# A Hawk/HGRN2 decoder block: four heads to a mask, and work moved between VectorE, ScalarE and GpSimd

## The chip, the cores and the metric

The kernel runs on all 8 cores of one Trainium2 chip. Each core takes two of the 16 sequences and works alone. The metric is the device time of the slowest core in microseconds, as the median of the runs.

## What is computed

One block with two parallel branches on a residual stream of 16 x 2048 x 1024 in float32. The input is normalised and projected to eight groups of 1024 columns. Branch A is a convolution, two block-diagonal gates and a linear recurrence. Branch B is chunked linear attention with a decay per channel, normalised per head and gated. The branches are gated, added and projected out. The part that the change touches most is branch B:

```python
att = jnp.where(causal, jnp.einsum('nbhtd,nbhsd->nbhts', q_in, k_in), 0.0)
o_intra = jnp.einsum('nbhts,nbhsv->nbhtv', att, v)
...
def step(state, inp):
    qc, kc, vc, dc = inp
    o = jnp.einsum('bhtd,bhdv->bhtv', qc, state)
    state = state * dc[..., None] + jnp.einsum('bhsd,bhsv->bhdv', kc, vc)
    return state, o
...
o = rms_norm(o, hg_norm_g[l]).reshape(bsz, s, HG_WIDTH).astype(x.dtype)
yb = o * jax.nn.silu(gb)
out_b = yb @ proj_b[l]
```

## The kernel before

A core works through eight tiles of 512 tokens, four per sequence. A tile goes through eleven projections in the order of the list `WORDER` (L354): xa, ga, gma, gb, i, q, f, pa, gmb, pb, wo. Each multiplies by a 1024 x 1024 bf16 weight in 64 matmuls of 512 columns. `proj_fm` (L386) and `proj_tm` (L398) make eight groups of eight matmuls; each group fills one PSUM bank, and a consumer function empties it. Four banks rotate for all uses (`next_ps`, L310). Weights stay in two buffers WS; `next_w` (L377) issues the load of the next projection when the present one begins in program order. These loads stand in GpSimd's queue. In the first tile they read float32 from the inputs and cast (L369), and SyncE writes a bf16 copy to memory (L371); later tiles load that copy (L374).

There is no scheduler. `emit` appends an operation to the list of its engine and notes the earlier operations that wrote or read its buffers; each engine runs its list in order and waits on semaphores for what was noted. Two writes of one buffer by the same engine also wait for each other, except on TensorE. So the order of the calls in the source is the order on each engine.

Branch A: the convolution runs on VectorE (L460, L463) as xa's consumer. The casts to bf16 (`cast_xc`, L456) are ScalarE's, after ga. After gma come the block-diagonal gates (L483 to L490), an Exp (A1, L495) and a VectorE pass (L498). Then gb (Silu on ScalarE, L502), A2 (Ln, L507), i (a cast on VectorE, L511), A3 (Exp, L517), and on VectorE two products and a scan per channel group (L520 to L524), and YA (L528) after all eight.

Branch B: after q, f, pa and gmb, 32 transposes (L599) prepare the keys, and the head loop works on four chunks of 128 tokens with eight heads each. Per head TensorE makes the attention product (L624), VectorE masks it into one of four ATT buffers (L628), TensorE adds two products into PO, the masked one (L640) and one with the state copy SBF (L642), and a third for the state update (L645), which VectorE applies (L647). The attention product runs two heads ahead within a chunk. After four heads ScalarE squares them, one instruction a head with an accumulated sum (L651), and VectorE makes the next SBF (L607). `stats` (L657) turns the sums into a factor by Ln and Exp (L662, L664), and VectorE multiplies PO by it into ONB (L666). `trans` (L670) transposes ONB (L676), and VectorE multiplies by the gain and the gate SGB into YB (L678), which pb reads. The last lines of the loop set the order:

```python
            heads(0, 0)
            heads(0, 1)
            for n in range(1, 4):
                heads(n, 0)
                stats(n - 1)
                heads(n, 1)
                trans(n - 1)
            stats(3)
            trans(3)
```

PO has two buffers (chunk parity), ONB and YB one each.

## Time and profile before

| what | value |
|---|---|
| median of 2 runs | 1952.41 us (1950.52 to 1954.3) |
| the profiled execution | 1944.55 us |
| its span, slowest core | 1942.9 us |
| spans of the eight cores | 1932.2 to 1942.9 us |
| mean granted TensorE clock of the cores | 0.870 to 0.873 |
| one steady tile (fourth, start of xa to start of the next xa) | 770.23 to 1002.92 us |

The span runs from the first to the last instruction of the slowest core, core 3. An instruction's idle time before it is how long its engine did nothing until it began, and the releaser is what ended that. PE is TensorE, DVE VectorE, ACT ScalarE, POOL GpSimd, SP SyncE. R and Q stand for the large buffers of tiles in float32 and bf16, PS for the rotating PSUM banks.

### The profile page before, as it was taken

How to read it: one execution, taken by the hardware profiler on the slowest of the kernel's cores; microseconds unless marked ns; L12 is line 12 of the kernel's file. 1: busy time of each engine (PE TensorE's matmuls, PEld its weight loads, DVE VectorE, ACT ScalarE, POOL GpSimd, SP SyncE). 2: the span in 40 equal slices, each digit the busy share in tenths (PEclk: the TensorE clock that was granted, in tenths of full speed). 3: DMA queues.
4: the chain of work that ended last, by engine and by line, in shares of the span. 5: the costliest groups of instructions: out<-in, count | busy, mean ns of one | idle time of the engine just before them, and what ended most of it. 6: DMA issues, size and time to landing. Idle time of an engine off the chain costs nothing.

```text
span 1942.9 us, 24804 instructions; the slowest of 8 cores (1932.2 to 1942.9 us)
## 1 busy us (share of the span) xinstructions
PE 1548.7 (80%) x7552; PEld 722.5 (37%) x7552; DVE 1092.8 (56%) x1916; ACT 1016.3 (52%) x2063; POOL 52.0 (3%) x94
## 2 busy tenths in 40 slices
PE   2796868997789958899589985899778996788956
PEld 1332433343333434333333433334333343333332
DVE  1426666276652964548654576627766186553864
ACT  3374533756257563566526573376624846257551
POOL 0000000000000000000000000000000000000000
PEclk9898869997799968999599995999879997899968
DMA  9999935342152412533135330434214332143311
GB/s 201 179 190 192 212 91 190 129 158 88 44 211 92 167 50 87 187 117 130 45 122 181 130 131 1 170 134 167 94 41 177 130 130 88 53 164 117 144 45 44
DMA packets 33407, 243.99 MB, mean 126 GB/s; under 512 B 2048, under 2 KB 2176, under 8 KB 22016
## 3 DMA queue, kind: packets, MB, share of 16 engines
q0 software_dynamic: 22816, 185.08, 30.0%
q1 hardware_dynamic: 10464, 57.33, 8.8%
q8 instruction: 65, 1.06, 0.2%
q14 instruction: 62, 0.51, 0.1%
HBM read 226.15 MB, written 39.85 MB: 137 GB/s over the span
## 4 chain that ended last, share of the span: by engine, by line
PE 60%; ACT 17%; issue 10%; DMA 7%; DVE 5%; DVEq 0%; ACTq 0%; POOL 0%; POOLq 0%; SPq 0%
PE PS L394 41%; PE PS L405 11%; DMA WS<-w_in 6%; ACT SQJ L651 2%; PE PO L640 2%; ACT R L495 2%; ACT R L542 2%; DVE XT L721 1%; ACT Q L582 1%; PE PS L624 1%; PE PS L645 1%; PE PS L676 1%; PE PO L642 1%; ACT SQJ L714 1%; DVE ATT L628 1%
## 5 line engine op out<-in xcount | busy, mean ns | idle before, releaser
L394 PE MATMUL PS<-HT,WS 128*128 128x512 bf16 x3584 | 832.1, 395 | 113.4 <-ACT R L459 38.9
L394 PEld LDWEIGHTS PS<-HT,WS 128*128 128x128 bf16 x3584 | 357.8, 101 | 582.5 <-issue 203.1
L640 PE MATMUL PO<-R,ATT 128*128 128x128 bf16 x256 | 72.3, 282 | 126.1 <-DVE ATT L628 126.1
L498 DVE SCALAR_TENSOR_TENSOR R<-R 128x512 f32<-128x512 f32 x64 | 39.8, 692 | 221.2 <-ACT R L495 221.2
L651 ACT ACTIVATE SQJ<-PO 128x128 bf16<-128x128 f32 x256 | 71.1, 278 | 165.5 <-PE PO L642 75.6
L463 DVE SCALAR_TENSOR_TENSOR R<-R,PAR 128x512 f32<-128x512 f32 x192 | 144.2, 751 | 20.7 <-DVE R L463 0.5
L443 ACT ACTIVATE HT<-PS,PAR 128x512 bf16<-128x512 bf16 x64 | 37.9, 703 | 205.5 <-PE PS L441 205.5
L394 PE MATMUL PS<-R,WS 128*128 128x512 bf16 x512 | 126.3, 413 | 12.9 <-DVE R L678 12.9
L394 PE MATMUL PS<-Q,WS 128*128 128x512 bf16 x512 | 114.2, 382 | 22.6 <-DVE Q L550 13.0
L511 DVE CAST R<-PS 128x512 bf16<-128x512 f32 x64 | 44.3, 692 | 146.5 <-PE PS L405 146.5
L405 PE MATMUL PS<-WS,Q 128*128 128x512 bf16 x512 | 112.8, 379 | 0.0
L405 PE MATMUL PS<-WS,HT 128*128 128x512 bf16 x512 | 111.8, 379 | 0.0
L545 DVE TENSOR_TENSOR_SCAN R<-ONES,R 128x512 f32<-128x512 f32 x64 | 75.4, 1210 | 38.6 <-ACT R L542 38.6
L647 DVE SCALAR_TENSOR_TENSOR TST<-TST,SM,PS 128x128 f32<-128x128 f32 x256 | 87.6, 342 | 16.3 <-PE PS L624 11.5
L628 DVE TENSOR_TENSOR ATT<-PS,MSK 128x128 bf16<-128x128 f32 x256 | 68.4, 283 | 42.6 <-PE PS L624 42.5
L459 ACT ACTIVATE R<-PS 128x512 f32<-128x512 f32 x64 | 36.0, 600 | 99.8 <-PE PS L394 63.7
L524 DVE TENSOR_TENSOR_SCAN R<-R,HST 128x512 f32<-128x512 f32 x64 | 82.1, 1283 | 6.7
L394 PEld LDWEIGHTS PS<-R,WS 128*128 128x128 bf16 x512 | 53.1, 105 | 84.3 <-issue 34.2
L374 POOL DMA_DIRECT2D WS<-wbf x77 | 41.0, 532 | 1583.5 <-PE PS L394 776.8
L640 PEld LDWEIGHTS PO<-R,ATT 128*128 128x128 bf16 x256 | 28.8, 113 | 145.3 <-issue 144.5
L394 PEld LDWEIGHTS PS<-Q,WS 128*128 128x128 bf16 x512 | 49.1, 98 | 86.6 <-issue 33.7
L721 DVE SCALAR_TENSOR_TENSOR XT<-XT,SMALL,FNG 128x1024 f32<-128x1024 f32 x32 | 39.0, 1280 | 69.6 <-ACT SMALL L718 69.6
(106 smaller groups left out, 2147.7 us busy)
## 6 DMA issues: line engine op xcount, KB each, us to landing
WS<-wbf POOLq DMA_DIRECT2D x77, 2048.0 KB, 8.8
wbf<-WS SPq DMA_DIRECT2D x11, 2048.0 KB, 14.0
XT<-x SPq DMA_DIRECT2D x8, 2048.0 KB, 15.2
WS<-w_in POOLq DMA_DIRECT2D x8, 2048.0 KB, 27.7
y<-XT SPq DMA_DIRECT2D x8, 2048.0 KB, 7.4
WS<-proj_a POOLq DMA_DIRECT2D x1, 2048.0 KB, 25.0
WS<-proj_b POOLq DMA_DIRECT2D x1, 2048.0 KB, 24.6
WS<-w_out POOLq DMA_DIRECT2D x1, 2048.0 KB, 27.9
```

What stands on the lines that cost most here:

```text
L374: P.emit("pool", lambda e, s=s, k=k: e.dma_start(out=WS[s][:, :, :].rearrange("p k n -> p (k n)"), in_=dram["wbf"][k]), reads=[b_WBF[k]], ...
L394: P.emit("pe", lambda e, W=W, ps=ps, k=k, m=m: e.matmul(ps[:, :], W[:, k, m * 128:(m + 1) * 128], src(k), start=(k == 0), stop=(k == 7)), ...
L405: P.emit("pe", lambda e, W=W, ps=ps, k=k, j=j, half=half: e.matmul(ps[:, :], src(k, j), W[:, k, half * 512:(half + 1) * 512], start=(k == ...
L463: P.emit("dve", lambda e, k=k: e.scalar_tensor_tensor(XC.ap(m), XA.ap(m, k, k + TT), par(P_CW + 8 * k + m), XC.ap(m), ALU.mult, ALU.add), ...
L511: P.emit("dve", lambda e: e.tensor_copy(VV.ap(j, half * 512, half * 512 + 512), ps[:, :]), reads=[bps], writes=VV.b(j, half * 512, half * ...
L524: P.emit("dve", lambda e, m=m: e.tensor_tensor_scan(MM.ap(m), AA.ap(m), XC.ap(m), HST[:, m:m + 1], ALU.mult, ALU.add), reads=AA.b(m) + XC. ...
L545: P.emit("dve", lambda e: e.tensor_tensor_scan(BB.ap(hd), ONES[:, 0:1].to_broadcast([128, TT]), SS.ap(hd), 0.0, ALU.mult, ALU.add), reads= ...
L628: P.emit("dve", lambda e: e.tensor_tensor(ATT[ai][:, :], ps_a[:, 0:128], MSK[:, :], ALU.mult), reads=[bps_a, b_MSK], writes=[b_ATT[ai]])
L640: P.emit("pe", lambda e, ai=ai, hs=hs: e.matmul(POn[:, hs], ATT[ai][:, :], VV.ap(n, hs.start, hs.stop), start=True, stop=False), reads=[b_ ...
L647: P.emit("dve", lambda e, ps_k=ps_k, hd=hd, gcol=gcols[hd]: e.scalar_tensor_tensor(TST[:, hd, :], TST[:, hd, :], gcol, ps_k[:, 0:128], ALU ...
L651: P.emit("act", lambda e, h2=h2: e.activation(SQJ[:, h2 * 128:(h2 + 1) * 128], POn[:, h2 * 128:(h2 + 1) * 128], AF.Square, accum_out=SMALL ...
L721: P.emit("dve", lambda e, j=j: e.scalar_tensor_tensor(XTt[:, j, :], XTt[:, j, :], SMALL[:, 48 + j:49 + j], FNG[:, :], ALU.mult, ALU.mult), ...
```

## The change

In the head loop the four heads of a half now share one PSUM bank and one mask instruction into one of two buffers ATT4, and this group runs one half ahead, across chunks too. The squares of a chunk are one ScalarE instruction, followed by a sum on VectorE. The normalised output ONB is made by eight scaled copies on ScalarE. The transposed output is scaled by the gain on ScalarE, and GpSimd multiplies it by the gate. Outside the head loop, i comes ahead of gb, `cast_xc` moves to VectorE, and YA is computed within the recurrence's loop. A2 then stands between i and A3, and gb after the recurrence.

```diff
-        ATT = [sb("ATT%d" % i, [128, 128], BF16) for i in range(4)]
+        ATT4 = [sb("ATT4_%d" % i, [128, 4, 128], BF16) for i in range(2)]
...
-            WORDER = ["xa", "ga", "gma", "gb", "i", "q", "f", "pa", "gmb", "pb", "wo"]
+            WORDER = ["xa", "ga", "gma", "i", "gb", "q", "f", "pa", "gmb", "pb", "wo"]
...
             def cast_xc(m):
-                P.emit("act", lambda e: e.activation(XCb.ap(m), XC.ap(m), AF.Copy), reads=XC.b(m), writes=XCb.b(m))
+                P.emit("dve", lambda e: e.tensor_copy(XCb.ap(m), XC.ap(m)), reads=XC.b(m), writes=XCb.b(m))
...
-            def cons_gb(m, ps, bps):
-                P.emit("act", lambda e: e.activation(SGB.ap(m), ps[:, :], AF.Silu), reads=[bps], writes=SGB.b(m))
-            proj_fm("gb", hsrc, hbuf, cons_gb)
+            def cons_v(j, half, ps, bps):
+                P.emit("dve", lambda e: e.tensor_copy(VV.ap(j, half * 512, half * 512 + 512), ps[:, :]),
+                       reads=[bps], writes=VV.b(j, half * 512, half * 512 + 512))
+            proj_tm("i", hsrc_tm, hbuf, cons_v)
...
-            P.emit("dve", lambda e: e.tensor_copy(HST[:, :], MM.ap3()[:, :, TT - 1]), reads=MM.ball(), writes=[b_HST])
-            for m in range(8):
                 P.emit("dve", lambda e, m=m: e.tensor_tensor(YA.ap(m), MM.ap(m), SG.ap(m), ALU.mult),
                        reads=MM.b(m) + SG.b(m), writes=YA.b(m))
+            P.emit("dve", lambda e: e.tensor_copy(HST[:, :], MM.ap3()[:, :, TT - 1]), reads=MM.ball(), writes=[b_HST])
+
+            def cons_gb(m, ps, bps):
+                P.emit("act", lambda e: e.activation(SGB.ap(m), ps[:, :], AF.Silu), reads=[bps], writes=SGB.b(m))
+            proj_fm("gb", hsrc, hbuf, cons_gb)
...
+            def att_group(n, half):
+                P.lab = "heads%d" % n
+                ps_a, bps_a = next_ps()
+                for hh in range(4):
+                    hd = half * 4 + hh
+                    P.emit("pe", lambda e, hh=hh, hd=hd: e.matmul(ps_a[:, hh * 128:(hh + 1) * 128], KT.ap(hd, n * 128, (n + 1) * 128), QT.ap(hd, n * 128, (n + 1) * 128), start=True, stop=True),
+                           reads=KT.b(hd) + QT.b(hd), writes=[bps_a])
+                gi = att_rr[0] % 2
+                att_rr[0] += 1
+                P.emit("dve", lambda e: e.tensor_tensor(ATT4[gi][:, :, :], ps_a[:, :].rearrange("p (h t) -> p h t", h=4),
+                                                        MSK[:, :].unsqueeze(1).to_broadcast([128, 4, 128]), ALU.mult),
+                       reads=[bps_a, b_MSK], writes=[b_ATT4[gi]])
+                pend_att[(n, half)] = gi
...
+                    att_group(0, 0)
+                nxt = (n, 1) if half == 0 else (n + 1, 0)
+                if nxt[0] < 4:
+                    att_group(*nxt)
...
-                    if hd in (3, 7):
-                        for h2 in range(hd - 3, hd + 1):
-                            P.emit("act", lambda e, h2=h2: e.activation(SQJ[:, h2 * 128:(h2 + 1) * 128], POn[:, h2 * 128:(h2 + 1) * 128], AF.Square,
-                                                                        accum_out=SMALL[:, smc + h2:smc + h2 + 1]),
-                                   reads=[b_POn[hd // 4]], writes=[b_SQJ, b_sm])
-                        if n + 1 < 4:
-                            emit_sbf(n + 1, hd // 4)
+                if n + 1 < 4:
+                    emit_sbf(n + 1, half)
 
             def stats(n):
...
+                P.emit("act", lambda e: e.activation(SQJ[:, :], POn[:, :], AF.Square), reads=b_POn, writes=[b_SQJ])
+                P.emit("dve", lambda e: e.reduce_sum(SMALL[:, smc:smc + 8], SQJ[:, :].rearrange("p (h v) -> p h v", h=8), axis=AX.X),
+                       reads=[b_SQJ], writes=[b_sm])
...
-                P.emit("dve", lambda e: e.tensor_tensor(ONB[:, :].rearrange("p (h v) -> p h v", h=8), POn[:, :].rearrange("p (h v) -> p h v", h=8),
-                                                        SMALL[:, smc + 16:smc + 24].unsqueeze(2).to_broadcast([128, 8, 128]), ALU.mult),
-                       reads=b_POn + [b_sm], writes=[b_ONB])
+                for hd in range(8):
+                    hs = slice(hd * 128, (hd + 1) * 128)
+                    P.emit("act", lambda e, hd=hd, hs=hs: e.activation(ONB[:, hs], POn[:, hs], AF.Copy, scale=SMALL[:, smc + 16 + hd:smc + 17 + hd]),
+                           reads=[b_POn[hd // 4], b_sm], writes=[b_ONB])
 
             def trans(n):
...
-                P.emit("dve", lambda e, cs=cs, ptb=ptb: e.scalar_tensor_tensor(YB.ap3(cs.start, cs.stop), ptb[:, :].rearrange("p (h t) -> p h t", h=8), par(P_HG),
-                                                                              SGB.ap3(cs.start, cs.stop), ALU.mult, ALU.mult),
-                       reads=[bpt, b_PAR] + SGB.ball(), writes=YB.ball())
+                P.emit("act", lambda e, cs=cs, ptb=ptb: e.activation(YB.ap3(cs.start, cs.stop), ptb[:, :].rearrange("p (h t) -> p h t", h=8), AF.Copy, scale=par(P_HG)),
+                       reads=[bpt, b_PAR], writes=YB.ball())
+                P.emit("pool", lambda e, cs=cs: e.tensor_tensor(YB.ap3(cs.start, cs.stop), YB.ap3(cs.start, cs.stop), SGB.ap3(cs.start, cs.stop), ALU.mult),
+                       reads=YB.ball() + SGB.ball(), writes=YB.ball())
```

ScalarE, the head loop of a tile from the copies of the transposed keys (L601) on; before:

```order
L601 ACTIVATE R<-PS 128x512 x8
L651 ACTIVATE SQJ,SMALL<-PO 128x128 x12
L662 ACTIVATE SMALL<-SMALL 128x8
L664 ACTIVATE SMALL<-SMALL 128x8
L651 ACTIVATE SQJ,SMALL<-PO 128x128 x8
L662 ACTIVATE SMALL<-SMALL 128x8
L664 ACTIVATE SMALL<-SMALL 128x8
```

The same place after the change (the copies of the keys are now L602, the squares L659, the copies into ONB L668, the transposed output L679):

```order
L602 ACTIVATE R<-PS 128x512 x8
L659 ACTIVATE SQJ<-PO 128x1024
L662 ACTIVATE SMALL<-SMALL 128x8
L664 ACTIVATE SMALL<-SMALL 128x8
L668 ACTIVATE ONB<-PO,SMALL 128x128 x8
L679 ACTIVATE R<-PS,PAR 128x8x128
L659 ACTIVATE SQJ<-PO 128x1024
```

The squares of chunk 1 stood ahead of the Ln of chunk 0; now they stand behind its transposed output.

VectorE, from the SBF pass of one half of the heads over the next half, before:

```order
L607 TENSOR_TENSOR SBF<-TST,SM 128x512
L666 TENSOR_TENSOR ONB<-PO,SMALL 128x1024
L628 TENSOR_TENSOR ATT<-PS,MSK 128x128
L647 SCALAR_TENSOR_TENSOR TST<-TST,SM,PS 128x128
L628 TENSOR_TENSOR ATT<-PS,MSK 128x128
L647 SCALAR_TENSOR_TENSOR TST<-TST,SM,PS 128x128 x3
L607 TENSOR_TENSOR SBF<-TST,SM 128x512
L678 SCALAR_TENSOR_TENSOR R<-PS,PAR,R 128x8x128
```

The same stretch after the change (mask L622, update L649, SBF L608, the new sum L660):

```order
L608 TENSOR_TENSOR SBF<-TST,SM 128x512
L660 TENSOR_REDUCE SMALL<-SQJ 128x8
L622 TENSOR_TENSOR ATT_0<-PS,MSK 128x512
L649 SCALAR_TENSOR_TENSOR TST<-TST,SM,PS 128x128 x4
L608 TENSOR_TENSOR SBF<-TST,SM 128x512
```

The sum has the place of the pass into ONB, one mask that of four, and the pass into YB is gone.

GpSimd, the first tile's last weight loads and what follows (the difference):

```order
 L369 DMA WS<-proj_b 128x8x1024
+L681 TENSOR_TENSOR R<-R 128x8x128 x4
 L369 DMA WS<-w_out 128x8x1024
-L374 DMA WS<-wbf 128x8192 x77
+L374 DMA WS<-wbf 128x8192 x10
```

The four multiplies of a tile stand between its load for pb and its load for wo.

## Rows read from the trace of the kernel before

**Rows 1.** The page's part 1: busy us, share of the span, instructions, by engine.
```profile
PE 1548.7 (80%) x7552; PEld 722.5 (37%) x7552; DVE 1092.8 (56%) x1916; ACT 1016.3 (52%) x2063; POOL 52.0 (3%) x94
```

**Rows 2.** Instructions by line, whole run: xcount, busy us, mean ns, idle before, releasers.
```profile
L640 PE MATMUL PO<-R,ATT 128*128 128x128 bf16 x256 | 72.3, 282 | 126.1 <-DVE ATT L628 126.1
...
L676 PE MATMUL PS<-IDB,ONB 128*128 128x128 bf16 x256 | 33.5, 311 | 24.8 <-DVE ONB L666 24.8
```

**Rows 3.** TensorE in order of time, fourth tile: start us, us, instruction, idle before.
```profile
839.36 8.75 PE L394 MATMUL PS<-HT,WS 128*128 128x512 bf16 x32 [2.64 <-ACT R L502]
...
943.94 1.06 PE L676 MATMUL PS<-IDB,ONB 128*128 128x128 bf16 x8
...
948.59 0.31 PE L645 MATMUL PS<-R 128*128 128x128 bf16 x1
...
953.54 1.06 PE L676 MATMUL PS<-IDB,ONB 128*128 128x128 bf16 x8
...
963.16 1.06 PE L676 MATMUL PS<-IDB,ONB 128*128 128x128 bf16 x8
...
967.25 1.01 PE L676 MATMUL PS<-IDB,ONB 128*128 128x128 bf16 x8 [3.03 <-DVE ONB L666]
...
969.87 15.66 PE L394 MATMUL PS<-R,WS 128*128 128x512 bf16 x64 [1.61 <-DVE R L678]
```

**Rows 4.** VectorE in order of time, the same tile and columns.
```profile
833.13 4.97 DVE L498 SCALAR_TENSOR_TENSOR R<-R 128x512 f32<-128x512 f32 x8 [25.64 <-ACT R L495]
...
929.20 0.29 DVE L628 TENSOR_TENSOR ATT<-PS,MSK 128x128 bf16<-128x128 f32 x1 [4.90 <-PE PS L624]
...
949.01 0.35 DVE L647 SCALAR_TENSOR_TENSOR TST<-TST,SM,PS 128x128 f32<-128x128 f32 x1
...
949.46 0.69 DVE L607 TENSOR_TENSOR SBF<-TST,SM 128x512 bf16<-128x512 f32 x1
```

**Rows 5.** Instructions by line, ScalarE's, columns as in rows 2.
```profile
L651 ACT ACTIVATE SQJ<-PO 128x128 bf16<-128x128 f32 x256 | 71.1, 278 | 165.5 <-PE PO L642 75.6 <-PE PS L645 70.0 <-PE PO L640 2.0
...
L485 ACT ACTIVATE Q<-PS,PAR 128x512 bf16<-128x512 f32 x64 | 47.3, 740 | 0.0
...
L502 ACT ACTIVATE R<-PS 128x512 bf16<-128x512 f32 x64 | 38.2, 597 | 37.1 <-PE PS L394 34.3
...
L443 ACT ACTIVATE HT<-PS,PAR 128x512 bf16<-128x512 bf16 x64 | 37.9, 703 | 205.5 <-PE PS L441 205.5
...
L714 ACT ACTIVATE SQJ<-XT 128x1024 bf16<-128x1024 f32 x32 | 34.2, 1068 | 32.9 <-DVE XT L706 31.0
```

**Rows 6.** Instructions by line, VectorE's, columns as in rows 2.
```profile
L647 DVE SCALAR_TENSOR_TENSOR TST<-TST,SM,PS 128x128 f32<-128x128 f32 x256 | 87.6, 342 | 16.3 <-PE PS L624 11.5 <-PE PS L676 0.5 <-PE PO L642 0.3
...
L524 DVE TENSOR_TENSOR_SCAN R<-R,HST 128x512 f32<-128x512 f32 x64 | 82.1, 1283 | 6.7
...
L666 DVE TENSOR_TENSOR ONB<-PO,SMALL 128x1024 bf16<-128x1024 f32 x32 | 39.2, 1224 | 46.5 <-ACT SMALL L664 46.5
...
L432 DVE TENSOR_SCALAR Q<-XT,SMALL 128x1024 bf16<-128x1024 f32 x32 | 21.9, 748 | 17.3 <-ACT SMALL L429 17.3
```

**Rows 7.** ScalarE in order of time, fourth tile, columns as in rows 3.
```profile
939.74 1.28 ACT L662 ACT_TABLE_LOAD   x1
...
965.20 0.21 ACT L662 ACTIVATE SMALL<-SMALL 128x8 f32<-128x8 f32 x1
...
965.50 0.21 ACT L664 ACTIVATE SMALL<-SMALL 128x8 f32<-128x8 f32 x1
```

**Rows 8.** Instructions by line, memsets of one column on two engines.
```profile
L199 POOL MEMSET const-float32-1.0<- 128x1 f32 x1 | 0.1, 98 | 0.0
...
L330 DVE MEMSET ONES<- 128x1 f32 x1 | 0.1, 59 | 0.0
```

**Rows 9.** The page's part 6: loads into WS, engine, xcount, KB, us to landing.
```profile
WS<-wbf POOLq DMA_DIRECT2D x77, 2048.0 KB, 8.8
...
WS<-w_out POOLq DMA_DIRECT2D x1, 2048.0 KB, 27.9
```

More of the change, by code:

```diff
@@ L261, in _build @@
         b_SBF = [Buf("SBF%d" % h) for h in range(8)]
-        b_ATT = [Buf("ATT%d" % i) for i in range(4)]
+        b_ATT4 = [Buf("ATT4_%d" % i) for i in range(2)]
         b_ONB = Buf("ONB")
@@ L508, in front @@
                        reads=MM.b(m), writes=MM.b(m))
-            def cons_v(j, half, ps, bps):
-                P.emit("dve", lambda e: e.tensor_copy(VV.ap(j, half * 512, half * 512 + 512), ps[:, :]),
-                       reads=[bps], writes=VV.b(j, half * 512, half * 512 + 512))
-            proj_tm("i", hsrc_tm, hbuf, cons_v)
             P.lab = "A3"
@@ L614, in heads @@
                 POn, b_POn = PO[n % 2], b_PO[n % 2]
-                smc = 64 + 24 * (n % 2)
-                b_sm = b_SMhg2[n % 2]
                 gcols = [SM2[:, 32 + hd * 4 + n:33 + hd * 4 + n] for hd in range(8)]
@@ L620, in heads @@
                     emit_sbf(0, 1)
-                def emit_att(hd):
-                    ps_a, bps_a = next_ps()
-                    P.emit("pe", lambda e: e.matmul(ps_a[:, 0:128], KT.ap(hd, n * 128, (n + 1) * 128), QT.ap(hd, n * 128, (n + 1) * 128), start=True, stop=True),
-                           reads=KT.b(hd) + QT.b(hd), writes=[bps_a])
-                    ai = att_rr[0] % 4
-                    att_rr[0] += 1
-                    P.emit("dve", lambda e: e.tensor_tensor(ATT[ai][:, :], ps_a[:, 0:128], MSK[:, :], ALU.mult),
-                           reads=[bps_a, b_MSK], writes=[b_ATT[ai]])
-                    return ai
-                if half == 0:
-                    pend_att.clear()
-                    pend_att[0] = emit_att(0)
-                    pend_att[1] = emit_att(1)
+                    att_group(0, 0)
+                nxt = (n, 1) if half == 0 else (n + 1, 0)
+                if nxt[0] < 4:
+                    att_group(*nxt)
+                P.lab = "heads%d" % n
+                gi = pend_att.pop((n, half))
                 for hd in range(half * 4, half * 4 + 4):
                     hs = slice(hd * 128, (hd + 1) * 128)
-                    if hd + 2 < 8:
-                        pend_att[hd + 2] = emit_att(hd + 2)
-                    ai = pend_att[hd]
-                    P.emit("pe", lambda e, ai=ai, hs=hs: e.matmul(POn[:, hs], ATT[ai][:, :], VV.ap(n, hs.start, hs.stop), start=True, stop=False),
-                           reads=[b_ATT[ai]] + VV.b(n), writes=[b_POn[hd // 4]])
+                    P.emit("pe", lambda e, hd=hd, hs=hs: e.matmul(POn[:, hs], ATT4[gi][:, hd % 4, :], VV.ap(n, hs.start, hs.stop), start=True, stop=False),
+                           reads=[b_ATT4[gi]] + VV.b(n), writes=[b_POn[hd // 4]])
                     P.emit("pe", lambda e, hd=hd, hs=hs: e.matmul(POn[:, hs], QT.ap(hd, n * 128, (n + 1) * 128), SBF[:, hd, :], start=False, stop=True),
```

## The prediction

> **What bounds the kernel now.** I read the page's busy shares first: TensorE is busy for 80% of the span and no other engine for more than 56% [rows 1], so the question is where TensorE waits. The instructions grouped by line say it: the product L640 waited 126.1 us for the mask L628, and the transposes L676 waited 24.8 us for the normalised output L666 [rows 2]. Both lie in the head loop. Then I read one steady tile, the fourth of eight, in order of time. The transposes of its four chunks start at 943.94, 953.54, 963.16 and 967.25 us, and the next projection (pb) at 969.87 [rows 3]. So a chunk costs 9.6 us, which the last one does not pay in full. The reader should see that the eight transposes of a chunk take 1.06 us, so matmuls of 128 columns follow each other every 0.107 us ((1.06 - 0.31) / 7): the 40 of a chunk are about 4.3 us of work in 9.6 us. The rest is waiting on a chain through ScalarE and VectorE. What the change is worth is what it does to that chain.
>
> **The chain after the change.** TensorE's program still has the transposes of chunk n-1 ahead of the products of chunk n+1. ScalarE's becomes Square(n), Ln, Exp, eight scaled copies, then the transposed output of the same chunk, then Square(n+1). On VectorE the new sum over squares stands behind the state updates and the SBF pass of the following chunk's first half. I follow the chain from the start of one set of transposes to the next.
>
> Up to that sum there are two paths. By ScalarE: the transposes and a handover 1.19 (1.06 and 0.13; between L645's end and L647's start lie 0.11 [rows 3, 4], and I use 0.15 for later handovers), the transposed output 1.17, Square 1.07, less an overlap of 0.08, and a handover: 3.5. The 1.17 is L443, a scaled copy of 512 elements at 0.703, and the 0.47 that 512 more cost between L502 and L714; the Square is L714 [rows 5]. By TensorE and VectorE: eight transposes 0.85 to the last one's issue, four attention products and twelve others 1.71, then 0.42 from the last L645 to its L647, 0.45 to the SBF pass and 0.62 for that: 4.0. PSUM has four rotating banks; after the change the third state product of a half reuses the bank that the transposes filled and ScalarE has yet to empty, which by the figures above adds 0.4. The 0.42 and 0.45 are differences between the starts of L645, L647 and L607; 0.62 is one of eight L498 passes in 4.97 us, where a single pass of this size takes 0.69, so passes overlap by some 0.08 [rows 3, 4]. So 4.4 where an SBF pass follows, 3.7 where only the updates do, 3.5 where no products are left.
>
> From the sum on all is serial. The sum is a new operation on 1024 elements: L432 reads 1024 in 0.748, L666 in 1.224, and the scan L524 takes 1.283 for 512 [rows 6]. I take 1.22, because L432 has one plain input and reduces nothing, and keep 0.75 and 1.28 as ends. (The Trainium skill, VectorE: DVE Perf Modes, The perf-mode tier table, gives tensor_reduce only the plain rate of one element a cycle. By that the lower end falls away; by L432's row the whole would be 4 x 0.47 x 8 = 15 us less. No row here shows a reduce.)
>
> Then a handover, Ln and Exp at 0.30 each from start to start [rows 7], and the eight copies. L651 gives 0.278 for 128 elements. The per-partition scale adds 0.106 (L443 against L502) [rows 5], and since every copy waits for the one before it (all eight write the one buffer ONB), the 0.095 between the end of Ln and the start of Exp comes on top [rows 7]: 0.48 each, 3.83 for eight. Ends: 0.373 without the scale's cost (2.98), 0.516 with L485's 0.143 for it (4.13). With the handovers the serial part is 1.22 + 0.15 + 0.60 + 3.73 + 0.15 = 5.85.
>
> Chunk to chunk that gives 4.4 + 5.85 = 10.25, then 9.55 and 9.35: **29.15 us** from the first transposes to the last, against 967.25 - 943.94 = 23.3 now. The last chunk, cheap now, then pays in full: its Square comes whole and behind the transposed output, and the copies are ScalarE's.
>
> Ahead of the first transposes VectorE makes four wide masks and three SBF passes at 0.62 and twelve updates at 0.26 (L647 less the overlap), with 0.2 more where an SBF pass waits for an update, from about 929.5 (the first mask, now at 929.20, then waits for four products): to 937.5 [rows 4, 6]. Sum, table load of 1.28, Ln, Exp, copies and handovers bring the first transposes to 944.6, 0.7 later than now [rows 7]. What the wide mask saves (0.62 for four instead of four small ones) is inside this; it buys nothing, because TensorE then waits for the transposes' input instead.
>
> Behind the last transposes (944.63 + 29.15 = 973.78) stand 1.19, the copy 1.17, a handover, GpSimd's multiply and another handover. GpSimd has no such row. From below, 0.748 (L432); from above, the scan's 2.5 ns per element, 2.57 [rows 6]. The only work that both engines do is a memset of one column, 98 ns on GpSimd and 59 on VectorE [rows 8]; that ratio on L666's 1.224 is 2.0, which I take. (The Trainium skill, GPSIMD Engine Reference, section 3.1, has 4497 ns for a two-input pass of 2048 elements. Half of that, 2.25, as an estimate, would add 0.25 x 8 = 2 us to the sum.) pb then starts at 978.4 instead of 969.87: **+8.6 us a tile**.
>
> **The other edits.** Projection i ahead of gb: its fifth group needs a bank that VectorE's first cast empties, and that cast stands behind the L498 passes, which end at 838.10 [rows 4]. TensorE resumes at about 838.85 instead of 839.36 [rows 3]: -0.5 a tile. The recurrence and YA then run some 14 us (one projection) earlier, under gb and q, and nobody waits for them. The XCb casts on VectorE fall into its idle 25.64 us ahead of L498 [rows 4], and their reader, the gate stage, starts only when gma ends: nothing. If that cover were gone, they would cost 8 x 0.62 = 5 us a tile at most.
>
> GpSimd's queue also issues the weight loads, and the load of wo now stands behind the four multiplies, so it starts with pb. In steady tiles it lands in 8.8 us, under pb's 15.66: hidden, with 6.9 us to spare [rows 3, 9]. In the first tile it is the float32 load, 27.9 to landing while other loads ran [rows 9]. Ends: no wait (as short as the bf16 load) and 12.2; I take 24 for the load alone, since it is nearer to its own row, so a wait of **8 us**, once.
>
> **The sum.** 8 x (8.6 - 0.5) + 8 = 72.8 us. On the profiled execution (1944.55; span 1942.9) that is 2017. That execution lies 7.9 us under the median of 1952.41, on which the sum would be 2025; I say 2021. With the low ends (copies 2.98, sum 0.75, multiply 0.75, no wait for wo) a tile loses 8.6 - 5.3 - 1.25 - 0.5 = 1.55, and the time is 1957; with the high ends 10.1, and 12 once: 2038, or 2045 on the median.
>
> **Rivals.** First, not slower: the copies do not pay for each other. If they followed at 0.2 us (0.278 less an overlap like VectorE's), eight would take 1.6; that takes 2.23 x 4 = 8.9 us from each tile, so 8 x (8.6 - 8.9 - 0.5) + 8 = 2 us, and the time stays at 1946 to 1954. For it: L651's own 0.278. Against: Exp starts 0.095 after Ln's end, and the copies are chained alike. It decides below 0.35 us a copy, where the loss is 39 us, 2%. (The Trainium skill, ScalarE: Activation LUTs, What ACT_TABLE_LOAD costs, has back-to-back activations overlap by about 93 ns, and a pointer operand add as much. By that a copy would take 0.278 and the whole 1966; L651's row agrees in size, but it has no such chain of copies.) Second, faster: the 126 us of mask waits go and nothing takes their place; with half of it saved, 1882. Against it stands TensorE's order, in which the transposes wait for the longer chain. Third, slower yet: GpSimd's multiply takes double my upper end, 5 us, so 3 x 8 = 24 us more, near 2045; for it speaks only that no row bounds it.
>
> **How the numbers follow.** Forecast 0.70; its low ends, within 2%, 0.07; first rival 0.12; second 0.04; third 0.07. Two per cent, 39 us, is about what a measurement tells from no change. So slower 0.77, same 0.19, faster 0.04. The range 1960 to 2048 leaves out the second rival, nearly all of the first and the last of the low ends, some 0.18.
>
> **What would show it.** Right: L640's wait nearly gone and the transposes' wait over 4 us a chunk; copies at about 0.48; transposes 9.3 to 10.3 apart, the last two as well; pb 4.7 us after the last transposes start (now 2.6), with GpSimd's multiply just ahead of it in the chain of waits; a wait of TensorE for w_out in the first tile alone. Wrong: copies under 0.35 apart, a multiply under 1 us or well over 2.6, or transposes under 8 us apart.

## The result, and the profile after

The changed kernel takes 2009.76 us (median of 11 runs), the kernel before 1961.26 us (10 runs, the first two among them): a ratio of 1.0249, 95% interval 1.0213 to 1.0286. It is slower by 2.5%, some 49 us. The prediction had said slower, 2021 us, in a range of 1960 to 2048.

In the profiled execution of the changed kernel two cores (2 and 3) were disturbed, so I read core 7, whose die was not: its span is 2003.1 us, against 1942.9 before. Instructions grouped by line, core 7, shapes kept apart; columns as in [rows 2]:

```profile
L394 PE MATMUL PS<-R,WS 128*128 128x512 bf16 x512 | 128.5, 418 | 30.2 <-POOL R L681 30.2
...
L405 PE MATMUL PS<-WS,Q 128*128 128x512 bf16 x512 | 112.7, 379 | 0.4 <-DMA WS<-w_out 0.4
L668 ACT ACTIVATE ONB<-PO,SMALL 128x128 bf16<-128x128 f32 x256 | 94.1, 367 | 23.7
...
L642 PE MATMUL PO<-R,ATT 128*128 128x128 bf16 x256 | 64.8, 267 | 3.7 <-DVE ATT L622 3.7
...
L647 PE MATMUL PS<-R 128*128 128x128 bf16 x256 | 64.1, 260 | 54.5 <-DVE ATT L622 52.9
...
L677 PE MATMUL PS<-IDB,ONB 128*128 128x128 bf16 x256 | 32.4, 305 | 173.1 <-ACT ONB L668 173.1
```

The change did what it says and lost by it. The mask wait of the masked product (L642, L640 before) went from 126.1 us [rows 2] to 3.7. But the transposes, which waited 24.8 for VectorE's ONB, now wait 173.1 for ScalarE's copies, and 54.5 stand ahead of L647: with four banks in turn, the fourth state product of a half takes the bank of the attention group ahead of it, which the mask must have read. That mask stands behind the sum on VectorE. In the fourth tile such a wait ends at 975.77 us, and the transposes behind it still wait 3.57 for ONB, so there the time would have been waited anyway. Together the lines waited 152 us before (1.6 of it at L645) and 231 now, and pb waits another 30.2 for GpSimd's multiply, 3.78 in a tile where it was 1.61 [rows 3]. TensorE's clock does not explain the loss: the mean granted on core 7 is 0.882, on core 3 of before 0.873.

TensorE in order of time, core 7, the fourth tile; columns as in [rows 3], whose rows answer to these:

```profile
865.16 7.07 PE L405 MATMUL PS<-WS,HT 128*128 128x512 bf16 x32 [2.39 <-DVE R L502]
...
968.86 1.01 PE L677 MATMUL PS<-IDB,ONB 128*128 128x128 bf16 x8 [4.80 <-ACT ONB L668]
...
979.55 1.01 PE L677 MATMUL PS<-IDB,ONB 128*128 128x128 bf16 x8 [3.57 <-ACT ONB L668]
...
988.68 1.01 PE L677 MATMUL PS<-IDB,ONB 128*128 128x128 bf16 x8 [5.24 <-ACT ONB L668]
998.05 1.01 PE L677 MATMUL PS<-IDB,ONB 128*128 128x128 bf16 x8 [8.36 <-ACT ONB L668]
1002.84 15.90 PE L394 MATMUL PS<-R,WS 128*128 128x512 bf16 x64 [3.78 <-POOL R L681]
```

The transposes are 10.69, 9.13 and 9.37 us apart (9.60, 9.62 and 4.09 before), and pb starts 4.79 after the last ones (2.62 before). What fills the time is in the chain that ended last, the stretch of the last chunk, core 7 (start us, us, engine and line):

```profile
990.95 0.92 ACT SQJ L659
991.97 1.23 DVE SMALL L660
993.28 0.22 ACT SMALL L662
...
993.88 0.22 ACT SMALL L664
...
994.18 0.38 ACT ONB L668
...
994.64 0.38 ACT ONB L668
...
998.05 1.02 PE PS L677 x8
999.21 1.12 ACT R L679
...
1000.48 2.12 POOL R L681
```

This is the chain of the prediction, link by link: Square, sum, Ln, Exp, eight copies 0.46 apart, transposes, the transposed output, the multiply. No two of its links overlap.

For the rest I use two measures of a tile that the first tile's weight loads can't blur. **Pitch**: from the first gate product of the second tile to that of the eighth, divided by six. **Head part**: from the first key transposes to pb, median of tiles 2 to 8. TensorE in order of time, before (core 3):

```profile
358.14 0.38 PE L483 MATMUL PS<-Q,WXb 128*128 128x512 bf16 x1
...
924.71 0.38 PE L599 MATMUL PS<-IDB,Q 128*128 128x128 bf16 x4 [0.93 <-ACT Q L582]
...
1749.48 0.38 PE L483 MATMUL PS<-Q,WXb 128*128 128x512 bf16 x1
```

and after (core 7):

```profile
366.19 0.38 PE L483 MATMUL PS<-Q,WXb 128*128 128x512 bf16 x1
...
948.83 0.38 PE L600 MATMUL PS<-IDB,Q 128*128 128x128 bf16 x4 [1.27 <-ACT Q L583]
...
1803.06 0.38 PE L483 MATMUL PS<-Q,WXb 128*128 128x512 bf16 x1
```

Before: (1749.48 - 358.14) / 6 = 231.89 us a tile, head part 45.5. After: 239.48, head part 53.8. Eight tiles of +7.59 are 60.7 us, and the spans differ by 60.2. The timed runs differ by 49: the profiled execution of before, at 1944.55, lies under every timed run of that kernel (1949.45 and up).

### The profile page after: what moved, and what is told of

The parts are those of the page before. It is cut to its first block, busy times and chain, and to the rows that moved or that the text cites. A ratio compares the mean times of both kernels' runs of the same rounds, so it can differ in the third digit from the quotient of the medians.

```text
span 2034.7 us, 24115 instructions; the slowest of 8 cores (1998.3 to 2034.7 us)
## 1 busy us (share of the span) xinstructions
PE 1564.1 (77%) x7552; PEld 727.2 (36%) x7552; DVE 1066.1 (52%) x1756; ACT 1031.6 (51%) x1791; POOL 121.3 (6%) x126
## 2 busy tenths in 40 slices
DMA packets 33402, 243.95 MB, mean 120 GB/s; under 512 B 2048, under 2 KB 2176, under 8 KB 22016
## 4 chain that ended last, share of the span: by engine, by line
PE 61%; ACT 17%; issue 8%; DVE 6%; DMA 6%; POOL 1%; ACTq 0%; DVEq 0%; POOLq 0%
PE PS L394 44%; PE PS L405 9%; ACT ONB L668 5%; DMA WS<-w_in 4%; DVE SMALL L660 2%; PE PS L677 2%; ACT R L543 1%; DVE XT L723 1%; DVE R L498 1%; DMA WS<-proj_a 1%; PE PS L618 1%; PE PS L600 1%; PE PS L647 1%; ACT SQJ L716 1%; ACT L583 1%
## 5 line engine op out<-in xcount | busy, mean ns | idle before, releaser
L394 PE MATMUL PS<-HT,WS 128*128 128x512 bf16 x3584 | 844.5, 400 | 88.8 <-ACT R L459 38.9
L677 PE MATMUL PS<-IDB,ONB 128*128 128x128 bf16 x256 | 32.4, 307 | 171.4 <-ACT ONB L668 171.4
L443 ACT ACTIVATE HT<-PS,PAR 128x512 bf16<-128x512 bf16 x64 | 37.9, 702 | 198.8 <-PE PS L441 198.8
L394 PE MATMUL PS<-Q,WS 128*128 128x512 bf16 x512 | 121.2, 399 | 19.7 <-DVE Q L551 10.0
L405 PE MATMUL PS<-WS,HT 128*128 128x512 bf16 x512 | 125.6, 408 | 13.8 <-DVE R L502 12.9
L697 DVE TENSOR_TENSOR Q<-PS,Q 128x512 bf16<-128x512 f32 x64 | 44.3, 692 | 139.7 <-PE PS L394 139.7
L647 PE MATMUL PS<-R 128*128 128x128 bf16 x256 | 65.9, 266 | 52.6 <-DVE ATT L622 50.9
L668 ACT ACTIVATE ONB<-PO,SMALL 128x128 bf16<-128x128 f32 x256 | 94.1, 367 | 23.7
L622 DVE TENSOR_TENSOR ATT<-PS,MSK 128x512 bf16<-128x512 f32 x64 | 43.2, 685 | 109.7 <-PE PO L642 65.1
L681 POOL TENSOR_TENSOR R<-R 128x1024 bf16<-128x1024 bf16 x32 | 67.8, 2120 | 502.4 <-ACT R L679 502.4
L677 PEld LDWEIGHTS PS<-IDB,ONB 128*128 128x128 bf16 x256 | 24.8, 139 | 177.3 <-issue 177.3
L533 ACT ACTIVATE Q<-PS 128x512 bf16<-128x512 f32 x64 | 38.2, 597 | 88.5 <-PE PS L394 88.5
```

Of the source, the lines that this page charges most:

```text
L394: P.emit("pe", lambda e, W=W, ps=ps, k=k, m=m: e.matmul(ps[:, :], W[:, k, m * 128:(m + 1) * 128], src(k), start=(k == 0), stop=(k == 7)), ...
L405: P.emit("pe", lambda e, W=W, ps=ps, k=k, j=j, half=half: e.matmul(ps[:, :], src(k, j), W[:, k, half * 512:(half + 1) * 512], start=(k == ...
L622: P.emit("dve", lambda e: e.tensor_tensor(ATT4[gi][:, :, :], ps_a[:, :].rearrange("p (h t) -> p h t", h=4), MSK[:, :].unsqueeze(1).to_broa ...
L647: P.emit("pe", lambda e, ps_k=ps_k, hd=hd, hs=hs: e.matmul(ps_k[:, 0:128], KTT.ap(hd, n * 128, (n + 1) * 128), VV.ap(n, hs.start, hs.stop) ...
L668: P.emit("act", lambda e, hd=hd, hs=hs: e.activation(ONB[:, hs], POn[:, hs], AF.Copy, scale=SMALL[:, smc + 16 + hd:smc + 17 + hd]), reads= ...
L677: P.emit("pe", lambda e, hd=hd, ptb=ptb: e.transpose(ptb[:, hd * 128:(hd + 1) * 128], ONB[:, hd * 128:(hd + 1) * 128], IDB[:, :]), reads=[ ...
```

## Experiments

My theory: the masks were a real gain, and the new normalisation, which lies whole on the chain between TensorE's stages, costs more. Rivals: the price is the copies alone; it is GpSimd's multiply; or the masks never gave anything. Each kernel was timed beside the kernel before on the same chip. First the numbers of all (us, medians of tiles 2 to 8 on the slowest profiled core, for after on core 7; the three steps are the distances between sets of transposes; R is the ratio to before):

| kernel | R [95%] | first transposes after the keys' | steps | last to pb | head part | pitch | 8 x (pitch - 231.89) |
|---|---|---|---|---|---|---|---|
| before | 1 | 19.4 | 9.61, 9.62, 4.09 | 2.62 | 45.5 | 231.89 | 0 |
| after | 1.0249 [1.0213, 1.0286] | 20.1 | 10.70, 9.12, 9.08 | 4.79 | 53.8 | 239.48 | 60.7 |
| e5_front_only | 0.9957 [0.9938, 0.9975] | 19.2 | 9.61, 9.61, 4.08 | 2.62 | 45.2 | 231.53 | -2.9 |
| e4_masks_only | 0.9701 [0.9674, 0.9727] | 16.0 | 7.92, 7.33, 3.75 | 3.00 | 38.0 | 225.29 | -52.8 |
| e11_front_masks | 0.9696 [0.9667, 0.9726] | 16.2 | 7.92, 7.32, 3.75 | 2.62 | 37.9 | 224.13 | -62.1 |
| e10_sum_only | 0.9881 [0.9857, 0.9905] | 18.1 | 9.10, 7.71, 5.74 | 2.62 | 43.3 | 229.15 | -21.9 |
| e1_onb_vector | 1.0009 [0.9979, 1.0039] | 18.1 | 9.10, 6.92, 6.66 | 5.06 | 46.1 | 231.66 | -1.8 |
| e2_yb_vector | 1.0204 [1.0182, 1.0227] | 19.7 | 10.49, 9.70, 8.13 | 2.62 | 50.9 | 236.70 | 38.5 |
| e9_squares_old | 1.0102 [1.0080, 1.0124] | 17.9 | 9.24, 9.24, 6.75 | 4.80 | 48.2 | 233.86 | 15.8 |
| e3_onb_unchained | 0.9929 [0.9902, 0.9955] | 16.5 | 8.43, 6.86, 6.78 | 5.74 | 44.3 | 230.34 | -12.4 |
| e6_onb_join | 1.0086 [1.0066, 1.0106] | 18.3 | 9.28, 7.71, 7.66 | 5.17 | 48.1 | 234.09 | 17.6 |
| e8_stats_first | 0.9513 [0.9491, 0.9536] | 14.9 | 7.17, 5.78, 3.75 | 2.62 | 34.2 | 220.15 | -93.9 |
| e7_combined | 0.9430 [0.9414, 0.9447] | 14.3 | 6.65, 5.25, 3.21 | 2.62 | 32.1 | 218.45 | -107.5 |

Eight pitches agree with the timed difference, (R - 1) times before's median, within 6 us for every kernel but after, where 61 stands against 49.

### The parts put in one by one

**e5_front_only**, before with the edits outside the head loop:

```diff
-            WORDER = ["xa", "ga", "gma", "gb", "i", "q", "f", "pa", "gmb", "pb", "wo"]
+            WORDER = ["xa", "ga", "gma", "i", "gb", "q", "f", "pa", "gmb", "pb", "wo"]
...
-                P.emit("act", lambda e: e.activation(XCb.ap(m), XC.ap(m), AF.Copy), reads=XC.b(m), writes=XCb.b(m))
+                P.emit("dve", lambda e: e.tensor_copy(XCb.ap(m), XC.ap(m)), reads=XC.b(m), writes=XCb.b(m))
...
```

> The kernel before with only the edits outside the head loop: i ahead of gb, the XCb casts on VectorE, YA inside the recurrence's loop. By the step of the prediction: 0.5 us a tile less, 4 us in all, a ratio of 0.998 to before, which a measurement hardly tells from 1; the stretch from the end of the gate stage to the key transposes some 0.5 us shorter. Rival (these edits hide a gain that the changed kernel's loss covers): a ratio under 0.99. Rival (they cost, through the first tile's weight loads): over 1.005.

Measured 0.9957. The sign and the order of size are right: these edits gain a little. A tile gives only 0.36 us of it; where the rest of the 8 us comes from, the profiles don't show.

**e4_masks_only**, before with the wide masks one half ahead, all else as before:

```diff
-                    if hd + 2 < 8:
-                        pend_att[hd + 2] = emit_att(hd + 2)
...
+                nxt = (n, 1) if half == 0 else (n + 1, 0)
+                if nxt[0] < 4:
+                    att_group(*nxt)
```

> The kernel before with the wide masks of four heads, one half ahead, and nothing else of the change. Chain theory: squares per half on ScalarE, Ln, Exp and one pass for ONB as before, but no small masks between; chunks 8.0 instead of 9.6 us apart, 4 to 5 us a tile less than before, about 1915 to 1925 us. Rival (the wide masks are what slows the changed kernel, through the PSUM banks): 1960 or more. Rival (the waits for the masks go and nothing takes their place): under 1880.

Measured 0.9701, a median of 1896.46 us: better than I expected. A tile gets 6.6 us shorter, and the steps fall from 9.61 to 7.92 and 7.33. So the masks were a true gain, 53 us in eight pitches, somewhat under half of the 126 that the product waited.

**e11_front_masks** is both together.

> Front edits and wide masks alone; squares, ONB and the transposed output as before. If the two parts add as measured alone (0.9957 and 0.9701), the ratio is 0.966, between 0.962 and 0.970. If they share the same waits, it stays at 0.970 or above.

Measured 0.9696, at the upper edge of the first case, and the interval reaches into the second: the ratio doesn't decide. By pitch the two parts give at least their sum (7.76 against 6.60 + 0.36 = 6.96). TensorE in order of time, core 3, one tile:

```profile
930.00 1.01 PE L679 MATMUL PS<-IDB,ONB 128*128 128x128 bf16 x8
...
937.92 1.01 PE L679 MATMUL PS<-IDB,ONB 128*128 128x128 bf16 x8
...
945.24 1.01 PE L679 MATMUL PS<-IDB,ONB 128*128 128x128 bf16 x8 [2.40 <-DVE TST L651]
948.99 1.01 PE L679 MATMUL PS<-IDB,ONB 128*128 128x128 bf16 x8 [2.74 <-DVE ONB L669]
951.61 15.54 PE L394 MATMUL PS<-R,WS 128*128 128x512 bf16 x64 [1.61 <-DVE R L681]
```

Here the transposes of the first two chunks wait for nothing, and the last chunk costs 3.75 us. But the waits for the masks are not simply gone. Over the whole run the masked product waits 3.7 us, and the state product takes over a part, by the bank that the mask must have read:

```profile
L649 PE MATMUL PS<-R 128*128 128x128 bf16 x256 | 67.5, 270 | 68.7 <-DVE ATT L622 59.1 <-DVE R L681 7.6
```

With 40.9 at the transposes the three lines wait 113 us, where before waited 152.

**e10_sum_only** adds the wide Square and the sum to that; ONB and YB stay VectorE's:

```diff
-                for h2 in range(half * 4, half * 4 + 4):
-                    P.emit("act", lambda e, h2=h2: e.activation(SQJ[:, h2 * 128:(h2 + 1) * 128], POn[:, h2 * 128:(h2 + 1) * 128], AF.Square,
-                                                                accum_out=SMALL[:, smc + h2:smc + h2 + 1]),
-                           reads=[b_POn[half]], writes=[b_SQJ, b_sm])
...
+                P.emit("act", lambda e: e.activation(SQJ[:, :], POn[:, :], AF.Square), reads=b_POn, writes=[b_SQJ])
+                P.emit("dve", lambda e: e.reduce_sum(SMALL[:, smc:smc + 8], SQJ[:, :].rearrange("p (h v) -> p h v", h=8), axis=AX.X),
+                       reads=[b_SQJ], writes=[b_sm])
```

> The reverse: front edits and wide masks of the change and, of its normalisation, only the wide Square and the sum on VectorE; ONB and the transposed output are VectorE's as before. Chain theory: the sum is on the path between the transposed output and Ln, so the ratio to the kernel before is 0.988 to 0.997, 2 to 3% above the same kernel with the old squares. If the prices of the parts do not add (the sum costs only where the copies to ONB follow it), it lies under 0.975.

Measured 0.9881, at the low end of the band and 1.9% above e11 (I had said 2 to 3): the price stands without the copies. VectorE in order of time, core 6, and below it ScalarE:

```profile
961.08 1.11 DVE L649 SCALAR_TENSOR_TENSOR TST<-TST,SM,PS 128x128 f32<-128x128 f32 x4
962.11 1.21 DVE L660 TENSOR_REDUCE SMALL<-SQJ 128x8 f32<-128x1024 bf16 x1
964.40 1.22 DVE L666 TENSOR_TENSOR ONB<-PO,SMALL 128x1024 bf16<-128x1024 f32 x1 [1.07 <-ACT SMALL L664]
```

```profile
963.42 0.21 ACT L662 ACTIVATE SMALL<-SMALL 128x8 f32<-128x8 f32 x1 [6.88 <-DVE SMALL L660]
```

ScalarE stands still for 6.88 us until VectorE has come through the updates to the sum. The Square itself had ended at 956.5. So the sum is paid for where it stands in VectorE's list. A tile's head part is 5.4 us longer than e11's (43.3 against 37.9) for four sums of 1.21; how much of that is the place and how much the length, this run does not tell apart.

**e1_onb_vector** adds the transposed output on ScalarE and the multiply on GpSimd. Seen from after, it takes the copies back:

```diff
-                for hd in range(8):
-                    hs = slice(hd * 128, (hd + 1) * 128)
-                    P.emit("act", lambda e, hd=hd, hs=hs: e.activation(ONB[:, hs], POn[:, hs], AF.Copy, scale=SMALL[:, smc + 16 + hd:smc + 17 + hd]),
-                           reads=[b_POn[hd // 4], b_sm], writes=[b_ONB])
+                P.emit("dve", lambda e: e.tensor_tensor(ONB[:, :].rearrange("p (h v) -> p h v", h=8), POn[:, :].rearrange("p (h v) -> p h v", h=8),
+                                                        SMALL[:, smc + 16:smc + 24].unsqueeze(2).to_broadcast([128, 8, 128]), ALU.mult),
+                       reads=b_POn + [b_sm], writes=[b_ONB])
```

> The changed kernel with the normalised output ONB made by one VectorE pass again, instead of eight ScalarE copies. Chain theory (the head loop lasts as long as the serial chain square, sum, Ln, Exp, ONB, transposes, transposed output): the copies' 3.6 us become one pass of 1.2 us, but the next wide mask stands behind that pass on VectorE and gives about 1 us of it back, so roughly 5 to 6 us a tile less than the changed kernel, 1955 to 1970 us. Rival (ScalarE's load sets the loop, not the chain): the copies' whole 94 us of busy time go, about 1915. Rival (the copies cost nothing that counts): 2009 as the changed kernel.

Measured 1.0009, a median of 1956.69 us, inside the band. So the ladder is complete. In pitch: front -0.36, masks -7.40, sum and Square +5.02, transposed output and multiply +2.51, copies +7.82; in all +7.59. The first two parts are worth 3%, and the three moves onto the chain take back 5.5%.

### One part taken out of the changed kernel

**e2_yb_vector**: YB is one VectorE pass again.

```diff
-                P.emit("act", lambda e, cs=cs, ptb=ptb: e.activation(YB.ap3(cs.start, cs.stop), ptb[:, :].rearrange("p (h t) -> p h t", h=8), AF.Copy, scale=par(P_HG)),
-                       reads=[bpt, b_PAR], writes=YB.ball())
-                P.emit("pool", lambda e, cs=cs: e.tensor_tensor(YB.ap3(cs.start, cs.stop), YB.ap3(cs.start, cs.stop), SGB.ap3(cs.start, cs.stop), ALU.mult),
+                P.emit("dve", lambda e, cs=cs, ptb=ptb: e.scalar_tensor_tensor(YB.ap3(cs.start, cs.stop), ptb[:, :].rearrange("p (h t) -> p h t", h=8), par(P_HG),
+                                                                              SGB.ap3(cs.start, cs.stop), ALU.mult, ALU.mult),
...
```

> The changed kernel with the transposed output multiplied by gain and gate in one VectorE pass again, so without the ScalarE copy of it and without GpSimd's multiply. Chain theory: 2.2 us less behind the last transposes of each tile, some 1 us less ahead of the last sum, 0.4 us more in two chunks where VectorE has the extra pass ahead of the sum: 2.5 us a tile, 20 us in all, 1985 to 1993 us. Rival (GpSimd's part is the whole loss): back to 1950 to 1965. Rival (it is hidden): 2009.

Measured 1.0204, a median of 1995.6 us, 3 us past the band. The tile gains 2.78 us, 2.17 of it behind the last transposes. That is 37% of the 7.59 that a tile lost, for ScalarE's transposed output and GpSimd's multiply together, so the rival by which the multiply is the whole loss falls.

**e9_squares_old**: the eight squares with accumulation are back behind each half (e10's diff the other way round).

> The changed kernel with one part undone: the squares and their sums are again ScalarE's eight small instructions with accumulation, behind each half, instead of one wide Square and a sum on VectorE; copies to ONB, transposed output and GpSimd's multiply stay as changed. Chain theory: the wide Square and the sum, 1.0 and about 1.3 us with a handover, lie between the transposed output and Ln in every chunk; without them ScalarE's Ln follows the first half's four squares. From the handovers measured so far the transposes should stand about 8.8, 8.8 and 7.0 us apart instead of 10.7, 9.1 and 9.05, and the first ones come about 2 us earlier: some 6 us a tile, a ratio to the kernel before of 0.995 to 1.003 (now 1.025). Rival, the copies to ONB alone are the price of the change: moving the squares back changes nothing that is waited for, and the ratio stays at 1.02 to 1.03.

Measured 1.0102: the rival falls, but I had expected a lower ratio. By tile the forecast holds: steps 9.24, 9.24 and 6.75 where I said 8.8, 8.8 and 7.0, the first transposes 2.2 us earlier, a pitch 5.6 us shorter where I said 6. The ratio misses because I took it from after's timed 1.0249, which is 12 us less than its eight tiles. ScalarE in order of time, core 0:

```profile
965.99 3.59 ACT L671 ACTIVATE ONB<-PO,SMALL 128x128 bf16<-128x128 f32 x8
969.48 0.27 ACT L654 ACTIVATE SQJ<-PO 128x128 bf16<-128x128 f32 x1
...
971.12 1.11 ACT L682 ACTIVATE R<-PS,PAR 128x1024 bf16<-128x1024 bf16 x1
972.99 0.28 ACT L654 ACTIVATE SQJ<-PO 128x128 bf16<-128x128 f32 x1 [0.77 <-PE PS L649]
...
975.23 3.59 ACT L671 ACTIVATE ONB<-PO,SMALL 128x128 bf16<-128x128 f32 x8
```

From copies to copies (9.24 us) ScalarE waits for another engine for 0.77 us only. With the squares and the copies both on it, ScalarE is simply full: that is the step that I had not counted in the 8.8.

### What a copy costs

**e3_onb_unchained**: the eight copies are noted as eight buffers, so none waits for the one before, and a transpose waits for its own copy alone.

```diff
-        b_ONB = Buf("ONB")
+        b_ONB = [Buf("ONB%d" % h) for h in range(8)]
...
-                           reads=[b_POn[hd // 4], b_sm], writes=[b_ONB])
+                           reads=[b_POn[hd // 4], b_sm], writes=[b_ONB[hd]])
...
-                           reads=[b_ONB, b_IDB], writes=[bpt])
+                           reads=[b_ONB[hd], b_IDB], writes=[bpt])
```

> The changed kernel with eight buffer records for ONB instead of one, so that the eight ScalarE copies no longer wait for each other; the transposes wait for the copy that they read. Chain theory with the chain of copies as its longest term: the copies follow at about 0.28 instead of 0.46 us, 1.3 us less a chunk, 5 us a tile, about 1968 us. Rival (0.46 us is what ScalarE takes for such a copy, waits or not): 2009 us.

Measured 0.9929: a larger gain than the chain theory's 1968 us. Two effects could do this, so **e6_onb_join** keeps the eight buffers but lets every transpose wait for all eight copies:

```diff
-                           reads=[b_ONB[hd], b_IDB], writes=[bpt])
+                           reads=b_ONB + [b_IDB], writes=[bpt])
```

> As e3_onb_unchained, but every transpose waits for all eight copies. If the copies' waiting for each other was the whole loss: as e3_onb_unchained, a ratio of 0.993 to before. If a part of that run's gain came from transposes that start with the first copies: the first transpose 0.85 us later a chunk, 3.4 us a tile, 27 us in all, a ratio near 1.007.

Measured 1.0086, near the second case: both effects are there, 1.6% each by the timed ratios, 43 and 30 us by eight pitches. ScalarE in order of time, e3, core 0:

```profile
954.36 2.17 ACT L668 ACTIVATE ONB<-PO,SMALL 128x128 bf16<-128x128 f32 x8
957.37 1.11 ACT L679 ACTIVATE R<-PS,PAR 128x1024 bf16<-128x1024 bf16 x1 [0.84 <-PE PS L618]
```

and e6, core 4:

```profile
1209.58 2.17 ACT L668 ACTIVATE ONB<-PO,SMALL 128x128 bf16<-128x128 f32 x8
1213.16 1.11 ACT L679 ACTIVATE R<-PS,PAR 128x1024 bf16<-128x1024 bf16 x1 [1.42 <-PE PS L677]
```

Eight copies take 2.17 us where they took 3.59: they start (2.17 - 0.367) / 7 = 0.26 us apart, against 0.46. In e6 the transposes then fill 1.42 us between the copies and the transposed output; in e3 they start with the first copies, and the gap is 0.84 or less.

### Versions that keep the gain

Both start from e11, the part that gains. **e8_stats_first** is e11 with Ln and Exp of chunk n-1 ahead of chunk n's squares on ScalarE, and ONB a step of its own:

```diff
             for n in range(1, 4):
-                heads(n, 0)
                 stats(n - 1)
+                heads(n, 0)
+                onb(n - 1)
                 heads(n, 1)
                 trans(n - 1)
...
+            onb(3)
```

> The wide masks and the edits outside the head loop, with squares, ONB and the transposed output as in the kernel before, and Ln and Exp of a chunk put ahead of the next chunk's squares on ScalarE. Chain theory: the pass into ONB no longer waits for those squares; chunks then go at VectorE's 6.9 to 7.1 us instead of the 7.9 and 7.3 of e4_masks_only, and with 0.5 a tile from outside the loop 16 us less than it, about 1881. Rival (that wait was not on the chain): 4 us less than e4_masks_only, 1893.

Measured 0.9513, a median of 1861.44 us, some 20 us better than I expected. The sums of chunk n-1 lie ready by then, so Ln and Exp wait for next to nothing and ONB no longer stands behind four squares. Its pass waited 26.8 us in e11, first line, and nothing in e8:

```profile
L669 DVE TENSOR_TENSOR ONB<-PO,SMALL 128x1024 bf16<-128x1024 f32 x32 | 39.1, 1222 | 26.8 <-ACT SMALL L667 25.8 <-ACT SQJ L654 1.0
...
L675 DVE TENSOR_TENSOR ONB<-PO,SMALL 128x1024 bf16<-128x1024 f32 x32 | 38.9, 1216 | 0.0
```

**e7_combined** also halves ONB between VectorE and four copies that don't wait for each other, and lets the squares go unchained:

```diff
+                P.emit("dve", lambda e: e.tensor_tensor(ONB[:, 0:512].rearrange("p (h v) -> p h v", h=4), POn[:, 0:512].rearrange("p (h v) -> p h v", h=4),
...
+                for hd in range(4, 8):
...
+                           reads=[b_POn[1]] + b_sm, writes=[b_ONB[hd]])
```

> As e8_stats_first, with ONB made half by one VectorE pass and half by four ScalarE copies that do not wait for each other, and with squares that do not wait for each other. Chain theory: VectorE's share of a chunk falls by 0.6 us, the squares follow faster, and a chunk takes some 6.3 us: about 1865. Rival (TensorE or the PSUM banks bound the loop by now): no better than e8_stats_first.

Measured 0.9430 (interval 0.9414 to 0.9447), a median of 1844.6 us: 5.7% faster than before, 8% faster than the changed kernel, and better than I expected. Which of its edits gives how much was not measured. TensorE in order of time, core 3:

```profile
905.96 1.01 PE L690 MATMUL PS<-IDB,ONB 128*128 128x128 bf16 x8
...
912.61 1.01 PE L690 MATMUL PS<-IDB,ONB 128*128 128x128 bf16 x8
...
917.86 1.01 PE L690 MATMUL PS<-IDB,ONB 128*128 128x128 bf16 x8 [0.34 <-DVE TST L652]
921.07 0.72 PE L690 MATMUL PS<-IDB,ONB 128*128 128x128 bf16 x8 [2.20 <-DVE ONB L676]
```

The steps are 6.65, 5.25 and 3.21 us. The 40 matmuls of a chunk are some 4.3 us of work; no products are left in the last step.

## Why the prediction was right, and where its numbers were off

| step of the prediction | said | measured |
|---|---|---|
| first transposes later | 0.7 | 0.7 (20.1 against 19.4) |
| steps between transposes | 10.25, 9.55, 9.35 | 10.70, 9.12, 9.08 |
| the sum on VectorE | 1.22 | 1.21 |
| a copy, start to start | 0.48 | 0.46 |
| last transposes to pb | 4.66 | 4.79 |
| GpSimd's multiply | 2.0 | 2.12 |
| a tile's head part | +8.6 | +8.3 |
| the rest of a tile | -0.5 | -0.7 (7.59 - 8.3) |
| wait for w_out, once | 8 | 0.4 |
| profile to profile | 72.8 | 60.2 |

The forecast rested on the order of the links, and that was right: the wait moved from the masks to ONB, because the order of TensorE's list puts the transposes ahead of the next products. The steps lie just outside the 9.3 to 10.3 that I had asked for, the first above and the other two below, and their sum, 28.90 against 29.15, is nearer than each of them: there errors cancel, which is luck.

The -0.5 of the other edits is there as forecast. The fifth group of the projection behind gma starts 9.46 us after the first (855.70 and 865.16), where it was 9.97 (829.39 and 839.36), and 9.46 in e5 too, in most tiles. How the rest of the tile then comes out also hangs on TensorE's clock: the second half of that projection takes 6.90 us, or 8.59 where the granted clock is low at its start, behind the wait for the bank (0.65 from 839.4 to 842 us in before, between the levels of 1.2 and 2.4 GHz, against 1.00, the upper level, from 865.2 to 868 in after). It took 8.59 in four of tiles 2 to 8 before, in two in after and in six in e5. So the -0.7 is not the step alone, and e5's pitch need not show the whole step.

Three terms were mis-sized.

**"I take 24 for the load alone"**, and so 8 us of wait for w_out. TensorE waited 0.4 for it. The loads of core 7, with queue, count, KB and us to landing:

```profile
WS<-w_in POOLq DMA_DIRECT2D x8, 2048.0 KB, 28.0
...
WS<-proj_a POOLq DMA_DIRECT2D x1, 2048.0 KB, 22.3
...
WS<-w_out POOLq DMA_DIRECT2D x1, 2048.0 KB, 16.6
```

Alone the load lands in 16.6 us, and pb, which runs from 282.18 us beside it, takes 16.12 in that tile: 0.4 is left. The 27.9 of [rows 9] was the time of a load among others. I stood nearer to its own row, and the low end, no wait, was the right one. It is most of the 12 us by which the profile-to-profile sum is too high.

**The 4.4 us up to the sum** were 4.96 in the first step (973.82 - 968.86, below). VectorE in order of time, after, core 7, and below it GpSimd:

```profile
972.37 1.52 DVE L608 TENSOR_TENSOR SBF<-TST,SM 128x512 bf16<-128x512 f32 x1
973.82 1.21 DVE L660 TENSOR_REDUCE SMALL<-SQJ 128x8 f32<-128x1024 bf16 x1
...
976.75 0.69 DVE L608 TENSOR_TENSOR SBF<-TST,SM 128x512 bf16<-128x512 f32 x1
```

```profile
971.23 2.12 POOL L681 TENSOR_TENSOR R<-R 128x1024 bf16<-128x1024 bf16 x1 [40.66 <-ACT R L679]
```

The SBF pass takes 1.52 us instead of 0.69 in just the place where GpSimd's multiply runs (971.23 to 973.35). It does so once in each of the eight tiles, and so it is in e1, e3, e6 and e9, which have the multiply; no other SBF pass of any kernel meets it, and none takes over 0.70. Over the whole run its mean is 794 ns in after and 690 in e2, which has no such multiply: 0.104 x 64 = 6.7 us. I had costed the multiply as work of GpSimd alone, and not as a delay of VectorE. The Trainium skill (SBUF — State Buffer, SBUF: two separate sides) says that GpSimd and a VectorE instruction with two inputs in SBUF take turns at one port pair, and that the one that comes second stands still until the other is through. The trace agrees: the pass ends 0.54 us after the multiply does.

**The base.** On the median I added the sum to 1952.41. The later runs of before put its median at 1954 to 1961, and after's excess is 49 us where eight tiles show 61. In the first tile, the stretch from the last gate product to the key transposes took 116.7 us in the profile of before, 120.3 in after and 118.6 to 133.1 in the other kernels, and on the eight cores of e10 alone from 114 to 133: it differs by as much as is missing here. That this is the cause I could not show; it stays open.

The prediction also read one row wrongly: it says that L651's row has no such chain as the copies. In before the squares of L651 all write SQJ, and ScalarE starts one 0.09 us after the read-out of the sum before it has ended (read-out 944.31 to 944.51, next square 944.60). So the rows of before held such a chain, and its 0.09 is the 0.095 that the prediction took from Ln and Exp: it spoke against the first rival.

Of the rivals, the first (copies that don't pay for each other) named the right quantity. In after the copies are chained, 0.46, so it falls; unchained they cost 0.26, and that alone gives 43 us back (e6: 60.7 - 17.6), where 1.42 us in each of 32 chunks is 45. The prediction's sentence from the Trainium skill (ScalarE: Activation LUTs, What ACT_TABLE_LOAD costs), by which back-to-back activations overlap and a copy would take 0.278, comes near the unchained 0.26 and does not fit after. The second rival (mask waits go, nothing takes their place, 1882) comes nearest in e11, 1893.87, though even there 68.7 us of waiting stand at the state product. In after the same change filled the gap. The third asked for a multiply of 5 us; it takes 2.12.
